# A mixture of experts in 32-token tiles, whose results TensorE adds onto the tokens in PSUM

## Chip, cores and metric
One core of one Trainium2 chip runs the whole program in one launch, in float32. The metric is device time in microseconds, the median of the timed runs; lower is better.

## Reference
Two layers over 256 latent tokens and 256 context tokens of width 1024. Layer one is a convolution module and a mixture of experts for 512 tokens, layer two windowed attention and a mixture of experts for the 256 latent tokens alone; then comes a final RMSNorm. The part that matters here:

```
# _route: sigmoid scores, the best group of 4 experts, in it the top 2 of 16 experts; weights sum to 1
gates = _route(h, router_w, router_b)                    # (256, 16), two entries per token
for e in range(16):
    act = silu(h @ w_gate[e]) * (h @ w_up[e])            # 1024 -> 512
    y = y + gates[:, e:e+1] * (act @ w_down[e])          # 512 -> 1024
x = x + g2 * y
out = rmsnorm(x, final_g)
```

## The kernel before
Each of 512 token-expert pairs of layer two gets a slot in a DRAM buffer `xs_d`, sorted by expert and padded to tiles of 64 slots. GpSimd scatters the token rows to their slots, then loads them back tile by tile, four tiles ahead. For each tile (a unit) TensorE transposes the rows, multiplies them by gate and up weights, transposes the activations and multiplies by the down weights; with 64 tokens to a tile, two halves of the output columns go to two groups of the array's columns. The weights of an expert, 6 MB, stand in one of three ring slots; SyncE refills a slot with gate and up once the last gate/up product on it is done, and with down once the last down product is. The number of units of each expert is only known on the chip, so each engine loops under conditions. VectorE multiplies the results by the modulation vector, GpSimd stores them back to `xs_d`, and after the last store four gathers bring each token's two rows, which VectorE weighs and adds onto the residual.

Of the kernel before, what the change touches and what calls it, by code (L numbers as in the profile page):

```python
# [15 lines left out]
ALU = mybir.AluOpType  # L16
ACT = mybir.ActivationFunctionType
# [23 lines left out]
TILES = (64, 64)  # L41
# [19 lines left out]
def shape_constants():  # L61

    i = np.arange(P)
    ident = np.eye(P)
    before = (i[:, None] < i[None, :]) * 1.0
    ones = np.ones((P, P))
    mask = np.zeros((P, NX, 2 * SEQ))
    for b in range(NX):
        mask[:, b, :SEQ] = np.where(np.abs(b * P + i[:, None] - np.arange(SEQ)[None, :]) <= WINDOW, 0.0, -BIG)
    inv = np.power(np.float32(THETA), -np.arange(ROPE_PAIRS, dtype=np.float32) / np.float32(ROPE_PAIRS))  # L70
    tok = np.arange(SEQ)
    ang = np.stack([(tok // GRID_W).astype(np.float32)[:, None] * inv,
                    (tok % GRID_W).astype(np.float32)[:, None] * inv], axis=1)
    cos, sin = np.cos(ang), np.sin(ang)
    rope = np.concatenate([np.stack([cos, cos], 2).reshape(SEQ, HD),
                           np.stack([-sin, sin], 2).reshape(SEQ, HD)], axis=1)
    rope = rope.reshape(NX, P, 2 * HD).transpose(1, 0, 2)
    down = np.concatenate([np.broadcast_to(NE - np.arange(NE), (P, NE)),
                           np.broadcast_to(NG - np.arange(NG), (P, NG))], axis=1)
    stack = (i[:, None] % 32 == np.arange(NE)[None, :]) * 1.0  # L80
    small = np.concatenate([ident, before, ones, rope.reshape(P, -1), down, stack], axis=1)
    return small.astype(np.float32), mask.reshape(P, -1).astype(np.float32)
# [19 lines left out]
def backbone(nc, x, c, ctx_in, c_ctx, w_mod, b_mod, norm1_g, norm2_g, w_pw1, b_pw1, w_dw, b_dw, ln_g, ln_b,  # L102
# [9 lines left out]
    with es:  # L112
# [14 lines left out]
        small = sb("small", [P, 3 * P + NX * 2 * HD + 2 * NE + NG])  # L127
# [4 lines left out]
        stack4 = small[:, 3 * P + NX * 2 * HD + NE + NG:]  # L132
# [98 lines left out]
        fin_b = Vb[:, 7, :]  # L231

        G1n, B2n, A2n, n2n = (Vb[:, i, :] for i in range(4))
        G2y = prod[:, 1, :]
# [31 lines left out]
        xs_zero_src, xs_zero = sem("xs_zero_src"), sem("xs_zero")  # L266
# [12 lines left out]
        y_ready_m, y_out = sems("y_ready_m"), [sems(f"y_out{l}_", XB) for l in L]  # L279
# [165 lines left out]
        def _(pool):  # L445
# [9 lines left out]
            credits = [signal for signal in (v_ready, *y_ready_m)]  # L455
# [48 lines left out]
            nc.gpsimd.memset(zrow, 0.0).then_inc(xs_zero_src, 1)  # L504
            pool.wait_ge(xs_zero_src, 1)
# [3 lines left out]
            def moe_rows(l):  # L509
# [20 lines left out]
                def unit(i, b):  # L530
                    with pool.If(i * XB + (b + XB) < total + 2):
                        wait_count(x_ready[l], i * XB + (b + 1))
                        load_rows(b, pool.snap(i * (XB * tile) + (b + XB) * tile))
                    if not isinstance(i, int) or i or b:
                        prev = (b - 1) % XB
                        wait_count(y_ready_m[l], i * XB + (b + CREDIT))
                        store_rows(Y[prev], pool.snap(i * (XB * tile) + (b - 1) * tile), y_out[l][prev])
                        pool.reg_add(stored[prev], stored[prev], 16 * g)
# [4 lines left out]
                units(pool, l, unit)  # L543
                wait_count(gu_ps[l], total)
                if l == 0:
                    for r in range(2):
                        pool.dma_start(G2b[r], row(mod_d[2, r, D:2 * D], P)).then_inc(vec_in, 16)
                else:
                    pool.dma_start(fin_b, row(final_g, P)).then_inc(fin_in, 16)
                wait_count(y_ready_m[l], total + CREDIT)  # L550
                store_rows(Y_last, pool.snap(total * tile - tile), y_last_out)
                for b in range(XB):
                    wait_count(y_out[l][b], pool.snap(stored[b]))
                pool.wait_ge(y_last_out, 16 * (GRP[0] + l * GRP[1]))

                for t in range(nt):
                    for k in range(2):
                        pool.indirect_dma_start(comb[2 * t + k], None, xs_d[0:ROWS, :],
                                                bass.IndirectOffsetOnAxis(ap=slot[:, k, t:t + 1].bitcast(mybir.dt.uint32), axis=0)).then_inc(got[t + l * k * NX], 16)
# [4 lines left out]
            for h in range(GRP[1]):  # L564
                part = slice(h * TILES[1], (h + 1) * TILES[1])
                pool.dma_start(G2y[part, :], row(mod_d[5, 0, D + h * HALF:D + (h + 1) * HALF], TILES[1])).then_inc(fin_in, 16)
# [4 lines left out]
        def _(act):  # L571
# [88 lines left out]
            def moe_act(l):  # L660
                act.wait_ge(routed, l + 1)
                g = GRP[l]

                def unit(i, b):
                    act.wait_ge(gu_ps[l], i * XB + (b + 1))
                    nc.scalar.activation(H[l], bank[0][:, 0:F // g], ACT.Silu).then_inc(silu_done[l], 1)  # L666
                    if l == 0 and (not isinstance(i, int) or i or b):
                        act.wait_ge(d_ps[l], i * XB + b)
                        prev, stores = (b - 1) % XB, i if b else i - 1
                        if not isinstance(stores, int) or stores > 0:  # L670
                            act.wait_ge(y_out[l][prev], stores * (16 * g))
                        nc.scalar.activation(Y[prev][:, 0:D // g], bank[2][:, 0:D // g], ACT.Copy).then_inc(y_ready_m[l], 1)  # L672
# [75 lines left out]

            for t in range(NX):
                n = NT + NX + t  # L750
                for half in range(2):
                    cols = slice(half * HALF, (half + 1) * HALF)
                    act.wait_ge(comb_done, NT + 2 * t + half + 1)
                    nc.scalar.activation(comb[2 * t + 1][:, cols], xr[:, t, cols], ACT.Square, accum_out=ssq_h[:, half, t:t + 1]).then_inc(ssq2_done, 1)
                    if half == 0:
                        act.wait_ge(ssq2_done, 3 * n + 1)
                        nc.scalar.activation(ssq[:, t:t + 1], ssq_h[:, 0, t:t + 1], ACT.Identity, bias=eps_t[:, 0:1], scale=1.0 / D).then_inc(ssq2_done, 1)
                act.wait_ge(ssq2_done, 3 * n + 3)
                nc.scalar.activation(rstd[:, t:t + 1], ssq_h[:, 1, t:t + 1], ACT.Sqrt, bias=ssq[:, t:t + 1], scale=1.0 / D).then_inc(sqrt_done, 1)
# [3 lines left out]
        def _(pe):  # L763
# [158 lines left out]

            def moe(l):
                pe.wait_ge(routed, l + 1)
                pe.reg_mov(at_unit, 0)
# [3 lines left out]
                def unit(slot, down_slot, down_use):  # L929
# [5 lines left out]
                    if down_use is not None:  # L935
                        pe.wait_ge(d_in[down_slot], 16 * down_use)
# [7 lines left out]
                def expert(e, r, use, prev_use):  # L944
# [4 lines left out]
                    unit(slot, prev_slot, prev_use)  # L949
                    with pe.If(n > 0):  # L950
# [15 lines left out]
                last_slot = RING[l][(NE - 1) % SLOTS]  # L966
                pe.wait_ge(d_in[last_slot], 16 * (USES[l][last_slot] + (NE - 1) // SLOTS + 1))
# [3 lines left out]
                nc.tensor.transpose(bank[6][:, 0:P], ident, ident).then_inc(moe_done, 1)  # L971
                pe.wait_ge(y_ready_m[l], u + CREDIT)

# [76 lines left out]
        def _(dve):  # L1050
# [200 lines left out]

            def moe_dve(l):
# [13 lines left out]
                def unit(i, b):  # L1266
# [7 lines left out]
                    if l == 1 and (not isinstance(i, int) or i or b):  # L1274
                        dve.wait_ge(d_ps[l], i * XB + b)
                        prev, stores = (b - 1) % XB, i if b else i - 1
                        if not isinstance(stores, int) or stores > 0:
                            dve.wait_ge(y_out[l][prev], stores * (16 * GRP[l]))
                        V_.tensor_tensor(Y[prev], bank[2][:, :], G2y, ALU.mult).then_inc(y_ready_m[l], 1)  # L1279
# [6 lines left out]
                if l == 1:  # L1286
                    dve.wait_ge(d_ps[l], total)
                    V_.tensor_tensor(Y_last, bank[2][:, :], G2y, ALU.mult).then_inc(y_ready_m[l], 1)
# [91 lines left out]
            dve.wait_ge(fin_in, 32)  # L1380
            moe_dve(1)
            for t in range(NX):
                dve.wait_ge(got[t], 48)
                step(V_.scalar_tensor_tensor(xr[:, t, :], comb[2 * t], wt[:, 0, t:t + 1], xr[:, t, :], ALU.mult, ALU.add))
                dve.wait_ge(got[NX + t], 48)
                for half in range(2):
                    cols = slice(half * HALF, (half + 1) * HALF)
                    V_.scalar_tensor_tensor(xr[:, t, cols], comb[2 * t + 1][:, cols], wt[:, 1, t:t + 1], xr[:, t, cols], ALU.mult, ALU.add).then_inc(comb_done, 1)
            dve.wait_ge(fin_in, 48)
            for t in range(NX):  # L1390
                dve.wait_ge(sqrt_done, 1 + NT + t + 1)
                step(V_.reciprocal(rstd[:, t:t + 1], rstd[:, t:t + 1]))
                V_.scalar_tensor_tensor(xr[:, t, :], xr[:, t, :], rstd[:, t:t + 1], fin_b, ALU.mult, ALU.mult).then_inc(out_ready, 1)
# [21 lines left out]
```

## Time and profile before

| | us |
|---|---|
| median of 3 runs | 1105.95 (1105.14 to 1106.15) |
| profiled execution | 1103.71 |
| its span in the trace | 1102.1 |

| engine | busy us | share of span |
|---|---|---|
| PE (TensorE matmul) | 894.4 | 81% |
| PEld (TensorE weight load) | 363.2 | 33% |
| DVE (VectorE) | 392.9 | 36% |
| ACT (ScalarE) | 228.4 | 21% |
| POOL (GpSimd) | 213.9 | 19% |

The span in 40 equal slices of 27.6 us; digits are busy tenths, PEclk the granted TensorE clock in tenths, GB/s what the 16 DMA engines moved. Layer two's routing and experts are the last eleven or so slices.

```profile
PE   3999999699328799999998099898719999787781
DVE  1297878646401111112111334782331212111113
PEclk9899999799659999999999599999859999998996
DMA  9989765992776999668999804503465889999964
GB/s 362 353 365 393 302 270 228 413 414 76 308 280 237 411 404 420 230 236 353 405 420 446 292 6 172 229 1 153 178 253 214 315 351 420 422 420 422 422 281 152
```

### The profile page before, as it was taken

The numbers are of one execution on the slowest core, as the hardware profiler recorded it, in microseconds if no ns is written. First come the engines' busy times: TensorE is split into PE (matmuls) and PEld (weight loads), VectorE is DVE, ScalarE is ACT, GpSimd is POOL, SyncE is SP. The second block draws the span as 40 slices with busy tenths as digits, with TensorE's granted clock in tenths as the row PEclk, the third lists the DMA queues.
The fourth block names the chain that finished last, engine by engine and source line by source line (L and its number), as shares of the span: only waits on it lengthen the run. The fifth ranks groups of instructions, "written<-read, shape, count | busy, mean of one in ns | idle before, by whom it ended". The sixth has DMA issues, their size and how long they took to land.

```text
span 1102.1 us, 11055 instructions
## 1 busy us (share of the span) xinstructions
PE 894.4 (81%) x3878; PEld 363.2 (33%) x3879; DVE 392.9 (36%) x816; ACT 228.4 (21%) x443; POOL 213.9 (19%) x272
## 2 busy tenths in 40 slices
PE   3999999699328799999998099898719999787781
PEld 2543433244202233333332044564313333222220
DVE  1297878646401111112111334782331212111113
ACT  3154444411200000000000241683300000000001
POOL 0186767400030011111110400000020111011002
PEclk9899999799659999999999599999859999998996
DMA  9989765992776999668999804503465889999964
GB/s 362 353 365 393 302 270 228 413 414 76 308 280 237 411 404 420 230 236 353 405 420 446 292 6 172 229 1 153 178 253 214 315 351 420 422 420 422 422 281 152
DMA packets 58444, 331.45 MB, mean 301 GB/s; under 512 B 5551, under 2 KB 13791, under 8 KB 29598
## 3 DMA queue, kind: packets, MB, share of 16 engines
q1 hardware_dynamic: 42272, 278.41, 62.8%
q0 software_dynamic: 15616, 51.92, 12.6%
q8 instruction: 28, 0.46, 0.2%
q10 hardware_dynamic: 510, 0.51, 0.1%
q14 instruction: 18, 0.15, 0.0%
HBM read 304.00 MB, written 26.90 MB: 300 GB/s over the span
## 4 chain that ended last, share of the span: by engine, by line
PE 58%; DMA 26%; DVE 5%; issue 4%; ACT 4%; POOL 2%; SPq 1%; POOLq 0%; DVEq 0%; ACTq 0%
DMA W<-in_moe_w_up 22%; PE bank L898 15%; PE bank L822 10%; PE bank L859 8%; PE bank L910 7%; PE bank L990 5%; PE bank L838 2%; PE bank L767 2%; PE bank L1022 2%; PE bank L1039 2%; POOL P L489 1%; DMA W<-xs_d,slot 1%; ACT W L729 1%; DMA P<-xs_d 1%; POOL xs_d L516 1%
## 5 line engine op out<-in xcount | busy, mean ns | idle before, releaser
L898 PE MATMUL bank<-W,P 128*64 128x512 f32 x1280 | 302.5, 628 | 47.5 <-DMA W<-in_moe_w_up 33.1
L898 PEld LDWEIGHTS bank<-W,P 128*64 128x64 f32 x1280 | 93.8, 144 | 227.4 <-issue 222.3
L1257 DVE COPY P<-bank 128x512 f32<-128x512 f32 x42 | 29.1, 692 | 346.2 <-PE bank L767 346.2
L910 PE MATMUL bank<-W,P 128*64 128x512 f32 x640 | 146.1, 598 | 1.8 <-DVE E L1279 1.2
L528 POOL DMA_DIRECT2D xs_d<-E x76 | 40.6, 535 | 458.8 <-ACT E L672 236.4
L822 PE MATMUL bank<-W 128*128 128x512 f32 x256 | 114.0, 605 | 1.6 <-DVE W L1096 1.6
L489 POOL TENSOR_TENSOR P<-P,prod 128x512 f32<-128x512 f32 x80 | 101.8, 1272 | 51.8 <-ACT prod L617 40.9
L666 ACT ACTIVATE P<-bank 128x256 f32<-128x256 f32 x40 | 15.4, 384 | 393.3 <-PE bank L898 393.3
L1131 DVE SCALAR_TENSOR_TENSOR bank<-vpad,par,bank 128x512 f32<-128x512 f32 x144 | 96.1, 748 | 0.0
L859 PE MATMUL bank<-W,P 128*128 128x512 f32 x192 | 85.4, 607 | 6.6 <-ACT P L633 5.9
L767 PE MATMUL bank<-small,P 128*128 128x128 f32 x248 | 48.7, 307 | 47.0 <-DVE P L1263 43.6
L822 PEld LDWEIGHTS bank<-W 128*128 128x128 f32 x256 | 48.9, 193 | 65.9 <-issue 65.9
L910 PEld LDWEIGHTS bank<-W,P 128*64 128x64 f32 x640 | 42.8, 136 | 76.7 <-issue 76.7
L767 PEld LDWEIGHTS bank<-small,P 128*128 128x128 f32 x248 | 30.9, 164 | 111.0 <-issue 63.3
L617 ACT ACTIVATE prod<-vpad,par 128x512 f32<-128x512 f32 x80 | 56.0, 719 | 34.8 <-POOL P L489 34.8
L990 PE MATMUL bank<-W,P 128*128 128x512 f32 x128 | 57.5, 609 | 1.7 <-ACT P L593 1.7
L859 PEld LDWEIGHTS bank<-W,P 128*128 128x128 f32 x192 | 37.3, 195 | 54.2 <-issue 51.7
L1273 DVE COPY P<-bank 128x256 f32<-128x256 f32 x40 | 17.0, 425 | 94.7 <-PE bank L767 94.7
L1263 DVE COPY P<-P 128x512 f32<-128x512 f32 x44 | 27.4, 622 | 35.2 <-DMA P<-xs_d 35.2
L516 POOL DMA_INDIRECT xs_d<-P,slot x4 | 3.9, 987 | 182.9 <-DVE slot L1249 181.9
L990 PEld LDWEIGHTS bank<-W,P 128*128 128x128 f32 x128 | 24.8, 196 | 31.9 <-issue 31.9
L838 PE MATMUL bank<-W,cs 128*32 128x512 f32 x288 | 32.5, 594 | 0.0
(230 smaller groups left out, 689.2 us busy)
## 6 DMA issues: line engine op xcount, KB each, us to landing
W<-in_moe_w_gate SPq DMA_DIRECT2D x32, 2048.0 KB, 11.0
W<-in_moe_w_up SPq DMA_DIRECT2D x32, 2048.0 KB, 15.5
W<-in_moe_w_down SPq DMA_DIRECT2D x32, 2048.0 KB, 13.9
W<-in_w_mod SPq DMA_DIRECT2D x16, 2048.0 KB, 11.8
W<-in_w_mod SPq DMA_DIRECT2D x12, 1024.0 KB, 16.0
P<-xs_d POOLq DMA_DIRECT2D x44, 256.0 KB, 7.1
xs_d<-E POOLq DMA_DIRECT2D x76, 128.0 KB, 6.0
xs_d<-prod POOLq DMA_DIRECT2D x1, 8704.0 KB, 43.7
```

The lines of the kernel that those rows point to most:

```text
L489: nc.gpsimd.tensor_tensor(u[:, m, :], u[:, m, :], prod[:, n % PB, :], ALU.add).then_inc(prod_added, 1)
L528: pool.dma_start(xs_d[bass.ds(at, tile), h * D // g:(h + 1) * D // g], src[h * tile:(h + 1) * tile, 0:D // g]).then_inc(signal, 16)
L617: nc.scalar.activation(to.rearrange("p (s t) -> p s t", s=2), vpad[:, m % 2, :, k:k + SEQ], ACT.Copy, scale=wdw[:, k, m:m + 1]).then_inc(p ...
L767: last = nc.tensor.transpose(dst[:, i * P:(i + 1) * P], src, ident)
L822: last = nc.tensor.matmul(bank[b][:, :], pw1[m // 2][:, j, half, m % 2 * P:(m % 2 + 1) * P], hT0[:, j, :], start=(n == 0), stop=(n == KD - 1))
L838: last = nc.tensor.matmul(bank[0][32 * g:32 * g + 32, :], c_wide[m][q], modk_w[m % 2][q][:, g * HALF:(g + 1) * HALF], start=(m == 0 and q ...
L859: last = nc.tensor.matmul(bank[2 * t + half][:, :], lhs[:, j, t * P:(t + 1) * P], rhs[:, j, half * HALF:(half + 1) * HALF], start=(j == 0) ...
L898: last = nc.tensor.matmul(bank[0][TILES[l] * h:TILES[l] * (h + 1), 0:2 * F // g].rearrange("p (u f) -> p u f", u=2), xt[:, j, q, :], gu_w[ ...
L910: last = nc.tensor.matmul(bank[2][TILES[l] * h:TILES[l] * (h + 1), 0:D // g], ht[:, j, q, :], d_w[slot][:, n * q + j, h * D // g:(h + 1) * ...
L990: last = nc.tensor.matmul(bank[b][:, :], hT1[:, j, t * P:(t + 1) * P], wqkv[:, j, cols * HALF:(cols + 1) * HALF], start=(j == 0), stop=(j ...
L1131: conv.then(V_.scalar_tensor_tensor(to, tap, wdw[:, k, m:m + 1], to, ALU.mult, ALU.add))
L1257: V_.tensor_copy(XT[l].rearrange("p (j q t) -> p j q t", j=n, q=g), bank[4][:, 0:D // g].rearrange("p (j t q) -> p j q t", j=n, q=g)).then ...
```

## The change
Layer one keeps its tiles of 64. In layer two a tile holds 32 slots, and each product is spread over four groups of the array's columns with a quarter of the output columns each. The weight loads are laid out for four row groups, so that a piece of DRAM that is contiguous is 4 KB in place of 8 KB. Nothing of layer two's results is stored or gathered. Four PSUM banks (`acc`) hold the residual of the 256 tokens from the start, put there by products with the identity. VectorE builds for each unit a matrix `Am` (slot of the tile by token, the routing weight where the token sits in that slot, zero elsewhere) from rows of slot numbers and weights that were copied over all partitions once, and TensorE adds `Am`^T times the scaled unit result onto the banks, eight products of 32 contraction rows. The final norm reads the banks.

```diff
-TILES = (64, 64)
+TILES = (64, 32)
 
...
+    place = (i[:, None] % TILES[1]) * 1.0
+    small = np.concatenate([ident, before, ones, rope.reshape(P, -1), down, stack, place], axis=1)
     return small.astype(np.float32), mask.reshape(P, -1).astype(np.float32)
...
-        G2y = prod[:, 1, :]
+        GD = D // GRP[1]
+        G2y = prod[:, 1, 0:GD]
+        slot_rows, wt_rows = prod[:, 0, :], prod[:, 2, :]
+        slot_diag, wt_diag = E[:, 0:HALF], E[:, HALF:2 * HALF]
+        hits, Ym, Am = E[:, 0:HALF], E[:, 2 * HALF:2 * HALF + GD], E[:, 3 * HALF:3 * HALF + NX * P]
+        acc = [bank[1 + 2 * q] for q in range(GRP[1])]
+        ssq_q = stat[:, 0:NX, 0, 0:GRP[1]]
...
-                    if not isinstance(i, int) or i or b:
+                    if l == 0 and (not isinstance(i, int) or i or b):
                         prev = (b - 1) % XB
                         wait_count(y_ready_m[l], i * XB + (b + CREDIT))
-                        store_rows(Y[prev], pool.snap(i * (XB * tile) + (b - 1) * tile), y_out[l][prev])
+                        store_rows(Y[prev], pool.snap(i * (XB * tile) + (b - 1) * tile), y_out[prev])
...
+                if l == 1:
+                    return
...
+                if l == 1:
+                    act.wait_ge(rows_ps, 1)
+                    nc.scalar.activation(slot_rows, bank[5][:, :], ACT.Copy).then_inc(rows_copied, 1)
+                    act.wait_ge(rows_ps, 2)
+                    nc.scalar.activation(wt_rows, bank[7][:, :], ACT.Copy).then_inc(rows_copied, 1)
...
+            def root(t):
+                act.wait_ge(ssq_sum, t + 1)
+                nc.scalar.activation(rstd[:, t:t + 1], ssq[:, t:t + 1], ACT.Sqrt, bias=eps_t[:, 0:1], scale=1.0 / D).then_inc(sqrt_done, 1)
+
+            act.wait_ge(spread_ps, 2)
             for t in range(NX):
-                n = NT + NX + t
...
+                for q in range(GRP[1]):
+                    nc.scalar.activation(R[:, (t * GRP[1] + q) * GD:(t * GRP[1] + q + 1) * GD], acc[q][:, t * GD:(t + 1) * GD], ACT.Square, accum_out=ssq_q[:, t, q:q + 1]).then_inc(ssq2_done, 1)
+                    if t and q == 1:
+                        root(0)
+            root(1)
...
+            def keep_x(qs):
+                for q in qs:
+                    nc.tensor.matmul(acc[q][:, :].rearrange("p (t d) -> p t d", t=NX), ident, xr[:, 0:NX, q * GD:(q + 1) * GD], start=True, stop=False)
+
+            def spread(final=False):
+                tile = TILES[1]
+                for t in range(NX):
+                    for q in range(GRP[1]):
+                        grp = slice(tile * q, tile * (q + 1))
+                        last = nc.tensor.matmul(acc[q][:, t * GD:(t + 1) * GD], Am[grp, t * P:(t + 1) * P], Ym[grp, :], start=False, stop=final and t == NX - 1)
+                return last
+
             def moe(l):
                 pe.wait_ge(routed, l + 1)
+                if l == 1:
+                    pe.wait_ge(diag_ready, 1)
+                    nc.tensor.matmul(bank[5][:, :], ones, slot_diag, start=True, stop=True).then_inc(rows_ps, 1)
+                    nc.tensor.matmul(bank[7][:, :], ones, wt_diag, start=True, stop=True).then_inc(rows_ps, 1)
+                    pe.wait_ge(h2_ready, NT + NX)
+                    keep_x((0, 1))
+                    pe.wait_ge(rows_copied, 2)
+                    keep_x((2, 3))
                 pe.reg_mov(at_unit, 0)
                 pe.wait_ge(x_ready[l], 1)
                 x_T(l)
...
                     pe.wait_ge(x_ready[l], u + 2)
                     x_T(l)
                     if down_use is not None:
+                        if l == 1:
+                            pe.wait_ge(y_ready_m[l], u)
+                            pe.wait_ge(a_ready, u)
+                            spread()
                         pe.wait_ge(d_in[down_slot], 16 * down_use)
                         pe.wait_ge(ht_ready[l], u)
                         pe.wait_ge(y_ready_m[l], u)
...
                     n = pe.value_load(more[0:1, bass.ds(e, 1)], min_val=0, max_val=MAXJ[l] - 1)
                     pe.wait_ge(gu_in[slot], 32 * use)
                     unit(slot, prev_slot, prev_use)
+                    if TILES[l] == 32:
+                        with pe.If(n > 0):
+                            with pe.Fori(0, (MAXJ[l] + 1) // 3) as o:
+                                with pe.If(o * 3 < n):
+                                    with pe.Fori(0, 3) as j:
+                                        with pe.If(o * 3 + j < n):
+                                            unit(slot, slot, use)
+                        return
                     with pe.If(n > 0):
                         unit(slot, slot, use)
                         with pe.If(n > 1):
...
                         expert(i * SLOTS + (r + 1), r + 1, i + (before[new] + 1 + (r + 1) // SLOTS), i + (before[r] + 1))
                 u = pe.snap(at_unit)
                 last_slot = RING[l][(NE - 1) % SLOTS]
+                if l == 1:
+                    pe.wait_ge(y_ready_m[l], u)
+                    pe.wait_ge(a_ready, u)
+                    spread().then_inc(spread_ps, 1)
                 pe.wait_ge(d_in[last_slot], 16 * (USES[l][last_slot] + (NE - 1) // SLOTS + 1))
                 pe.wait_ge(ht_ready[l], u)
                 pe.wait_ge(y_ready_m[l], u)
                 down(l, last_slot)
-                nc.tensor.transpose(bank[6][:, 0:P], ident, ident).then_inc(moe_done, 1)
+                if l == 0:
+                    nc.tensor.transpose(bank[6][:, 0:P], ident, ident).then_inc(moe_done, 1)
                 pe.wait_ge(y_ready_m[l], u + CREDIT)
+                if l == 1:
+                    pe.wait_ge(a_ready, u + CREDIT)
+                    spread(True).then_inc(spread_ps, 1)
 
             pe.wait_ge(mod_row, 2)
             pe.wait_ge(pw2_in, 16)
...
+            def rows_over_partitions():
+                V_.memset(Ym, 0.0)
+                V_.memset(Am, 0.0)
+                for to, col in ((slot_diag, slot_f), (wt_diag, wt)):
+                    for k in range(2):
+                        for t in range(NX):
+                            n = k * NX + t
+                            last = V_.tensor_scalar(to[:, n * P:(n + 1) * P], ident, col[:, k, t:t + 1], None, ALU.mult)
+                last.then_inc(diag_ready, 1)
+                V_.tensor_copy(place[:, :], place0).then_inc(place_ready, 1)
+                dve.wait_ge(rows_copied, 2)
+
+            def find_hits(n):
+                dve.wait_ge(place_ready, n)
+                V_.scalar_tensor_tensor(hits, slot_rows, place[:, 0:1], wt_rows, ALU.is_equal, ALU.mult).then_inc(hits_ready, 1)
+
+            def join_hits(n):
+                dve.wait_ge(hits_ready, n)
+                V_.tensor_tensor(Am, hits[:, 0:NX * P], hits[:, NX * P:2 * NX * P], ALU.add).then_inc(a_ready, 1)
+                V_.tensor_scalar(place[:, :], place[:, :], float(TILES[1]), None, ALU.add).then_inc(place_ready, 1)
+
             def moe_dve(l):
 
                 def xt_copy():
...
                     dve.wait_ge(ht_ps[l], i * XB + (b + 1))
                     V_.tensor_copy(HT[l], bank[6][:, 0:F // GRP[l]]).then_inc(ht_ready[l], 1)
                     if l == 1 and (not isinstance(i, int) or i or b):
+                        find_hits(i * XB + b)
                         dve.wait_ge(d_ps[l], i * XB + b)
-                        prev, stores = (b - 1) % XB, i if b else i - 1
-                        if not isinstance(stores, int) or stores > 0:
-                            dve.wait_ge(y_out[l][prev], stores * (16 * GRP[l]))
-                        V_.tensor_tensor(Y[prev], bank[2][:, :], G2y, ALU.mult).then_inc(y_ready_m[l], 1)
+                        V_.tensor_tensor(Ym, bank[2][:, 0:GD], G2y, ALU.mult).then_inc(y_ready_m[l], 1)
+                        join_hits(i * XB + b)
 
                 x_copy(0, 0)
                 dve.wait_ge(xt_ps[l], 1)
...
                 x_copy(0, 1)
                 total = units(dve, l, unit)
                 if l == 1:
+                    find_hits(total)
+                    dve.wait_ge(spread_ps, 1)
+                    join_hits(total)
                     dve.wait_ge(d_ps[l], total)
-                    V_.tensor_tensor(Y_last, bank[2][:, :], G2y, ALU.mult).then_inc(y_ready_m[l], 1)
+                    V_.tensor_tensor(Ym, bank[2][:, 0:GD], G2y, ALU.mult).then_inc(y_ready_m[l], 1)
 
...
-            dve.wait_ge(fin_in, 32)
+            rows_over_partitions()
+            dve.wait_ge(fin_in, 16 * (GRP[1] + 1))
             moe_dve(1)
-            for t in range(NX):
-                dve.wait_ge(got[t], 48)
-                step(V_.scalar_tensor_tensor(xr[:, t, :], comb[2 * t], wt[:, 0, t:t + 1], xr[:, t, :], ALU.mult, ALU.add))
-                dve.wait_ge(got[NX + t], 48)
-                for half in range(2):
-                    cols = slice(half * HALF, (half + 1) * HALF)
-                    V_.scalar_tensor_tensor(xr[:, t, cols], comb[2 * t + 1][:, cols], wt[:, 1, t:t + 1], xr[:, t, cols], ALU.mult, ALU.add).then_inc(comb_done, 1)
-            dve.wait_ge(fin_in, 48)
-            for t in range(NX):
+            dve.wait_ge(spread_ps, 2)
+
+            def sum_squares(t):
+                dve.wait_ge(ssq2_done, 3 * (NT + NX) + GRP[1] * (t + 1))
+                V_.tensor_reduce(ssq[:, t:t + 1], ssq_q[:, t, :], AX.X, ALU.add).then_inc(ssq_sum, 1)
+
+            def scale_out(t):
                 dve.wait_ge(sqrt_done, 1 + NT + t + 1)
                 step(V_.reciprocal(rstd[:, t:t + 1], rstd[:, t:t + 1]))
-                V_.scalar_tensor_tensor(xr[:, t, :], xr[:, t, :], rstd[:, t:t + 1], fin_b, ALU.mult, ALU.mult).then_inc(out_ready, 1)
+                for q in range(GRP[1]):
+                    cols = slice(q * GD, (q + 1) * GD)
+                    dve.wait_ge(ssq2_done, 3 * (NT + NX) + GRP[1] + q + 1)
+                    last = V_.scalar_tensor_tensor(xr[:, t, cols], acc[q][:, t * GD:(t + 1) * GD], rstd[:, t:t + 1], fin_b[:, cols], ALU.mult, ALU.mult)
+                last.then_inc(out_ready, 1)
+
+            sum_squares(0)
+            scale_out(0)
+            sum_squares(1)
+            scale_out(1)
```

## Rows read from the trace of the kernel before

**Rows 1.** Stretches: length, busy (instructions) per engine, PEclk, DMA share, GB/s.
```profile
840.00:860.00 20.00, 20.00 (x96) 6.82 (x92) 4.14 (x8) 0.77 (x2) 1.65 (x3) 1.00 0.77 289
...
1020.00:1040.00 20.00, 15.50 (x67) 5.27 (x64) 3.20 (x7) 0.77 (x2) 1.62 (x3) 0.91 1.02 421
```

**Rows 2.** Groups by shape, from 785 us to the end.
```profile
L898 PE MATMUL bank<-W,P 128*64 128x512 f32 x576 | 139.3, 640 | 31.7 <-DMA W<-in_moe_w_up 27.4 <-issue 3.5 <-DVE P L1257 0.8
L910 PE MATMUL bank<-W,P 128*64 128x512 f32 x288 | 65.8, 598 | 1.2 <-DVE E L1279 1.2
```

**Rows 3.** Chain that ended last, its end: start us, us, what.
```profile
1030.50 15.55 DMA W<-in_moe_w_up
...
1046.49 15.06 DMA W<-in_moe_w_up
...
1061.67 8.58 PE bank L898 x32
...
1087.71 5.68 DMA W<-xs_d,slot
```

More of the change, by code:

```diff
@@ L80, in shape_constants @@
     stack = (i[:, None] % 32 == np.arange(NE)[None, :]) * 1.0
-    small = np.concatenate([ident, before, ones, rope.reshape(P, -1), down, stack], axis=1)
+    place = (i[:, None] % TILES[1]) * 1.0
+    small = np.concatenate([ident, before, ones, rope.reshape(P, -1), down, stack, place], axis=1)
     return small.astype(np.float32), mask.reshape(P, -1).astype(np.float32)
@@ L126, in backbone @@
         xr = sb("xr", [P, NT, D])
-        small = sb("small", [P, 3 * P + NX * 2 * HD + 2 * NE + NG])
+        small = sb("small", [P, 3 * P + NX * 2 * HD + 2 * NE + NG + 1])
         ident, before, ones = small[:, 0:P], small[:, P:2 * P], small[:, 2 * P:3 * P]
@@ L131, in backbone @@
         down_g = small[:, 3 * P + NX * 2 * HD + NE:3 * P + NX * 2 * HD + NE + NG]
-        stack4 = small[:, 3 * P + NX * 2 * HD + NE + NG:]
+        stack4 = small[:, 3 * P + NX * 2 * HD + NE + NG:3 * P + NX * 2 * HD + 2 * NE + NG]
+        place0 = small[:, 3 * P + NX * 2 * HD + 2 * NE + NG:]
+        place = sb("place", [P, 1])
         cT = sb("cT", [P, 2, KD])
@@ L230, in backbone @@
         oT = P2[:, 0:2048].rearrange("p (j t) -> p j t", j=KD)
-        fin_b = Vb[:, 7, :]
+        fin_b = vpad[:, :, :, :].rearrange("p a s t -> p (a s t)")[:, 0:D]
         G1n, B2n, A2n, n2n = (Vb[:, i, :] for i in range(4))
-        G2y = prod[:, 1, :]
+        GD = D // GRP[1]
[5 more added lines that the diff above has]
+        ssq_q = stat[:, 0:NX, 0, 0:GRP[1]]
         c_in, cs_zero, cs_ready = sem("c_in"), sem("cs_zero"), sem("cs_ready")
@@ L265, in backbone @@
         routed, scattered = sem("routed"), sem("scattered")
-        xs_zero_src, xs_zero = sem("xs_zero_src"), sem("xs_zero")
+        xs_zero = sem("xs_zero")
         L = range(2)
@@ L278, in backbone @@
         ht_ps, ht_ready = sems("ht_ps"), sems("ht_ready")
-        y_ready_m, y_out = sems("y_ready_m"), [sems(f"y_out{l}_", XB) for l in L]
+        y_ready_m, y_out = sems("y_ready_m"), sems("y_out", XB)
+        diag_ready, rows_ps, rows_copied = sem("diag_ready"), sem("rows_ps"), sem("rows_copied")
+        hits_ready, place_ready, a_ready = sem("hits_ready"), sem("place_ready"), sem("a_ready")
+        spread_ps, ssq_sum = sem("spread_ps"), sem("ssq_sum")
         y_last_out = sem("y_last_out")
@@ L453, in _ @@
                 nc.gpsimd.memset(cum[i][:, :], 0.0).then_inc(vpad_zero, 1)
-            credits = [signal for signal in (v_ready, *y_ready_m)]
+            credits = [signal for signal in (v_ready, *y_ready_m, a_ready)]
             for i, signal in enumerate(credits):
@@ L502, in _ @@
             pool.dma_start(b2b, row(b_pw2[0], P)).then_inc(vec_in, 16)
-            nc.gpsimd.memset(zrow, 0.0).then_inc(xs_zero_src, 1)
-            pool.wait_ge(xs_zero_src, 1)
+            nc.gpsimd.memset(zrow, 0.0).then_inc(vpad_zero, 1)
+            pool.wait_ge(vpad_zero, 6)
             pool.dma_start(xs_d[0:ROWS, :].rearrange("(p a) (b n) -> p (a b) n", p=P, n=HALF),
@@ L543, in moe_rows @@
                 units(pool, l, unit)
+                if l == 1:
+                    return
                 wait_count(gu_ps[l], total)
[L545 to L549, printed above, removed]
+                for r in range(2):
+                    pool.dma_start(G2b[r], row(mod_d[2, r, D:2 * D], P)).then_inc(vec_in, 16)
                 wait_count(y_ready_m[l], total + CREDIT)
@@ L552, in moe_rows @@
                 for b in range(XB):
-                    wait_count(y_out[l][b], pool.snap(stored[b]))
-                pool.wait_ge(y_last_out, 16 * (GRP[0] + l * GRP[1]))
+                    wait_count(y_out[b], pool.snap(stored[b]))
+                pool.wait_ge(y_last_out, 16 * GRP[0])
                 for t in range(nt):
@@ L558, in moe_rows @@
                         pool.indirect_dma_start(comb[2 * t + k], None, xs_d[0:ROWS, :],
-                                                bass.IndirectOffsetOnAxis(ap=slot[:, k, t:t + 1].bitcast(mybir.dt.uint32), axis=0)).then_inc(got[t + l * k * NX], 16)
+                                                bass.IndirectOffsetOnAxis(ap=slot[:, k, t:t + 1].bitcast(mybir.dt.uint32), axis=0)).then_inc(got[t], 16)
             moe_rows(0)
@@ L565, in _ @@
                 part = slice(h * TILES[1], (h + 1) * TILES[1])
-                pool.dma_start(G2y[part, :], row(mod_d[5, 0, D + h * HALF:D + (h + 1) * HALF], TILES[1])).then_inc(fin_in, 16)
+                pool.dma_start(G2y[part, :], row(mod_d[5, 0, D + h * GD:D + (h + 1) * GD], TILES[1])).then_inc(fin_in, 16)
+            pool.dma_start(fin_b, row(final_g, P)).then_inc(fin_in, 16)
             moe_rows(1)
@@ L670, in unit @@
                         if not isinstance(stores, int) or stores > 0:
-                            act.wait_ge(y_out[l][prev], stores * (16 * g))
+                            act.wait_ge(y_out[prev], stores * (16 * g))
                         nc.scalar.activation(Y[prev][:, 0:D // g], bank[2][:, 0:D // g], ACT.Copy).then_inc(y_ready_m[l], 1)
@@ L747, in _ @@
             moe_act(1)
+            def root(t):
+                act.wait_ge(ssq_sum, t + 1)
+                nc.scalar.activation(rstd[:, t:t + 1], ssq[:, t:t + 1], ACT.Sqrt, bias=eps_t[:, 0:1], scale=1.0 / D).then_inc(sqrt_done, 1)
+            act.wait_ge(spread_ps, 2)
             for t in range(NX):
-                n = NT + NX + t
-                for half in range(2):
-                    cols = slice(half * HALF, (half + 1) * HALF)
[L753 to L759, printed above, removed]
+                for q in range(GRP[1]):
[3 more added lines that the diff above has]
+            root(1)
         @block.tensor
@@ L1379, in _ @@
             route(1, NX)
-            dve.wait_ge(fin_in, 32)
+            rows_over_partitions()
+            dve.wait_ge(fin_in, 16 * (GRP[1] + 1))
             moe_dve(1)
-            for t in range(NX):
-                dve.wait_ge(got[t], 48)
-                step(V_.scalar_tensor_tensor(xr[:, t, :], comb[2 * t], wt[:, 0, t:t + 1], xr[:, t, :], ALU.mult, ALU.add))
-                dve.wait_ge(got[NX + t], 48)
-                for half in range(2):
-                    cols = slice(half * HALF, (half + 1) * HALF)
-                    V_.scalar_tensor_tensor(xr[:, t, cols], comb[2 * t + 1][:, cols], wt[:, 1, t:t + 1], xr[:, t, cols], ALU.mult, ALU.add).then_inc(comb_done, 1)
-            dve.wait_ge(fin_in, 48)
-            for t in range(NX):
+            dve.wait_ge(spread_ps, 2)
[3 more added lines that the diff above has]
+            def scale_out(t):
                 dve.wait_ge(sqrt_done, 1 + NT + t + 1)
                 step(V_.reciprocal(rstd[:, t:t + 1], rstd[:, t:t + 1]))
-                V_.scalar_tensor_tensor(xr[:, t, :], xr[:, t, :], rstd[:, t:t + 1], fin_b, ALU.mult, ALU.mult).then_inc(out_ready, 1)
+                for q in range(GRP[1]):
[7 more added lines that the diff above has]
+            scale_out(1)
 _INS = ["x", "c", "ctx", "c_ctx", "w_mod", "b_mod", "norm1_g", "norm2_g", "conv_w_pw1", "conv_b_pw1", "conv_w_dw",
```

## The prediction
> Layer two's experts have two limits. At first TensorE is full at clock 1.00 while the DMA moves only 289 GB/s; later the DMA is full at 421 GB/s and TensorE waits, 27.4 us in all, for up weights [rows 1, 2]. The up loads then go out 16.0 us apart [rows 3], though one expert's 6.29 MB need only 14.9 us at 421 GB/s: the rest is a unit's rows, 256 KB in and 256 KB out.
>
> A unit now costs TensorE 139.3/18 = 7.7 us for gate and up and 3.7 us for down (576 instructions are 18 units) [rows 2]. Four column groups halve that, less some issue cost: about 4.2 and 2.1 us. With transposes (0.7) and the spread (eight products of 256 columns, 3.5 us one after another, 0.9 to 1.3 if the four row groups run together) I estimate 8.2 us per unit. I guess 25 units, so 12.8 us per expert on the mean, under the DMA's period, which falls to about 15.4 us because the stores are gone and loads are halved. From the first refill, near 830 us, thirteen refills at 15.4 us plus some 8 us of early gaps bring the last up weights near 1036 us instead of 1061.6: minus 26 us.
>
> Behind the last up weights stand 40.5 us now, with the 8.58 us product, a down product for each of two units, store, gather (5.68) and combination [rows 3]. Afterwards: 4.5 gate/up, 2 x 2.1 down, 3 spreads of 1.1, 1.5 for transposes and copies, half a chance of a second unit (4), squares 4.5, root and scaling 2.2, output 3: about 27 us, so minus 13 us. The rows over partitions and the residual's products hide behind the scatter, or cost 1 us. Sum: minus 38 us from 1105.95, about 1068 us.
>
> The strongest way to the other side is that the four-way groups don't run together and the many short products on 32 rows cost as much as before, so that 26 units of 11 us or more, bound by TensorE, end near 1130 us.
>
> I predict 1068 us, 8 in 10 between 1052 and 1086; faster 0.95, within 0.2% 0.01, slower 0.04.

## The result and the profile after

The changed kernel took 1093.39 us (median of 4 runs, 1092.65 to 1094.98) beside 1106.05 us of the kernel before: ratio 0.9885, 95% interval 0.9866 to 0.9904, so 1.15% faster. The profiled execution's span went from 1102.1 to 1091.2 us. Forecast were 1068 us and a range of 1052 to 1086.

The stretches that answer to [rows 1], from the windows view of the changed kernel (same columns), with one stretch at the end more:

```profile
840.00:860.00 20.00, 17.89 (x295) 9.85 (x291) 6.68 (x21) 0.56 (x2) 1.07 (x2) 1.00 0.63 232
...
1020.00:1040.00 20.00, 16.07 (x230) 8.75 (x230) 5.73 (x19) 0.56 (x2) 1.07 (x2) 0.91 1.03 407
...
1060.00:1080.00 20.00, 17.40 (x278) 9.74 (x278) 6.42 (x20) 2.04 (x4) 0.00 (x0) 1.00 0.00 0
```

In the full stretch the DMA moves 407 GB/s, not 421, at a share of 1.03. And for the last 20 us of TensorE's work the DMA moves nothing: all weights are there, and TensorE is behind.

The groups by shape from 785 us on, answering to [rows 2]; L915 is gate and up, L927 down, L949 the spread:

```profile
L915 PE MATMUL bank<-W,P 128*32 128x256 f32 x1536 | 106.7, 438 | 60.3 <-DMA W<-in_moe_w_up 40.3 <-issue 19.4 <-DVE P L1335 0.5
...
L927 PE MATMUL bank<-W,P 128*32 128x256 f32 x768 | 46.4, 382 | 0.0
L949 PE MATMUL bank<-E 32*128 32x256 f32 x400 | 29.6, 411 | 2.8 <-DVE E L1327 2.3 <-DVE E L1368 0.5
```

1536 instructions of 64 to a unit are 24 units. The products are as cheap as hoped. What is new is "issue", idle time that no semaphore explains: 19.4 us in eight pauses, where [rows 2] have 3.5 in two. Three of the eight are not new in kind: 1.2 us ahead of and 2.3 us inside the first product of expert 2 (before the change 1.05 us ahead of it), and 3.1 us ahead of expert 5 (before the change 2.5), where the loop over experts, three to a pass, goes back to its start for the first time. The other five, 12.8 us, stand between the last unit of an expert with several units and the first of the next, as the timeline of the changed kernel (start, us, engine, line, operation, in brackets the idle time before it) shows at the end:

```profile
1003.35 5.38 PE L915 MATMUL bank<-W,P 128*32 128x256 f32 x64 [5.76 <-DMA W<-in_moe_w_up]
...
1022.66 5.35 PE L915 MATMUL bank<-W,P 128*32 128x256 f32 x64 [3.20 <-issue]
...
1034.77 0.40 PE L915 MATMUL bank<-W,P 128*32 128x256 f32 x4
...
1035.53 0.51 SPq L371 DMA_DIRECT2D W<-in_moe_w_up  x1
...
1035.46 1.15 PE L949 MATMUL bank<-E 32*128 32x256 f32 x16
...
1036.54 1.93 PE L927 MATMUL bank<-W,P 128*32 128x256 f32 x32
...
1038.40 0.33 PE L784 MATMUL bank<-small,P 128*128 128x128 f32 x1
...
1041.55 5.06 PE L915 MATMUL bank<-W,P 128*32 128x256 f32 x64 [2.81 <-issue]
...
1050.10 3.66 PE L915 MATMUL bank<-W,P 128*32 128x256 f32 x64
...
1060.09 3.66 PE L915 MATMUL bank<-W,P 128*32 128x256 f32 x64 [2.75 <-issue]
...
1080.30 1.15 PE L949 MATMUL bank<-E 32*128 32x256 f32 x16 [0.55 <-DVE E L1368]
```

The units of experts 13 to 16 begin at 1003.35, 1022.66, 1041.55 and 1060.09 us: about 18.9 us for two units. At full clock a unit takes 7.16 us from start to start: 3.59 for gate and up, 0.37 for transposes, 1.07 for the spread, 1.87 for down and 0.26 for the last transpose. The rest is the pause (3.20, 2.81, 2.75 us) and, behind the first two of them, a first product of 5.35 and 5.06 us instead of 3.66. The DMA needs only 15.74 us per expert. The last up weights were issued at 1035.53 and landed, at the 15.1 us that the page gives as the median, near 1050.6 us; TensorE took them up 9.5 us later, at 1060.09.

So two equal numbers hide two changes. The last up weights land 11 us earlier (1061.6 to 1050.6), which is the whole gain; half of that is there at the fourth refill, first of the kernel before, then of the changed one:

```profile
896.78 0.38 SPq L359 DMA_DIRECT2D W<-in_moe_w_gate  x1
```

```profile
891.23 0.38 SPq L371 DMA_DIRECT2D W<-in_moe_w_gate  x1
```

The rest comes as the refills follow each other at 15.74 us in place of 16.2 (gate loads at 949.07 and 965.27 us in the kernel before). And the time behind the last up weights is 40.6 us, as against 40.5 [rows 3]. There the removed stores, gathers and combination save some 11 us (from the end of the last down product to the end of the span 22.4 us before, 11.4 us now), and TensorE's lag and the last expert's second unit take them back.

### The profile page after: what moved, and what is told of

The parts are those of the page before. It is cut to its first block, busy times and chain, and to the rows that moved or that the text cites. A ratio compares the mean times of both kernels' runs of the same rounds, so it can differ in the third digit from the quotient of the medians.

```text
span 1091.2 us, 14974 instructions
## 1 busy us (share of the span) xinstructions
PE 877.3 (80%) x5691; PEld 395.4 (36%) x5692; DVE 403.6 (37%) x931; ACT 229.0 (21%) x457; POOL 195.1 (18%) x241
## 4 chain that ended last, share of the span: by engine, by line
PE 61%; DMA 22%; DVE 5%; issue 5%; ACT 4%; POOL 2%; SPq 1%; POOLq 0%; DVEq 0%; ACTq 0%
DMA W<-in_moe_w_up 19%; PE bank L915 16%; PE bank L839 10%; PE bank L876 8%; PE bank L927 7%; PE bank L1047 5%; PE bank L855 2%; PE bank L784 2%; PE bank L1079 2%; PE bank L1096 2%; PE bank L949 2%; POOL P L501 1%; POOL xs_d L528 1%; ACT W L746 1%; DMA P<-xs_d 1%
## 5 line engine op out<-in xcount | busy, mean ns | idle before, releaser
L915 PE MATMUL bank<-W,P 128*32 128x256 f32 (+1 forms) x2240 | 269.3, 494 | 74.9 <-DMA W<-in_moe_w_up 45.7
L915 PEld LDWEIGHTS bank<-W,P 128*32 128x32 f32 (+1 forms) x2240 | 104.4, 130 | 215.7 <-issue 189.3
L1335 DVE COPY P<-bank 128x256 f32<-128x256 f32 (+1 forms) x48 | 26.5, 553 | 318.0 <-PE bank L784 318.0
L927 PE MATMUL bank<-W,P 128*32 128x256 f32 (+1 forms) x1120 | 126.8, 450 | 0.6 <-DVE P L1351 0.6
L839 PE MATMUL bank<-W 128*128 128x512 f32 x256 | 114.0, 605 | 1.6 <-DVE W L1153 1.6
L683 ACT ACTIVATE P<-bank 128x128 f32<-128x128 f32 (+1 forms) x46 | 15.1, 329 | 408.6 <-PE bank L915 408.6
L784 PE MATMUL bank<-small,P 128*128 128x128 f32 x210 | 45.8, 309 | 30.6 <-DVE P L1341 28.0
L927 PEld LDWEIGHTS bank<-W,P 128*32 128x32 f32 (+1 forms) x1120 | 46.0, 118 | 62.5 <-issue 50.1
L536 POOL DMA_DIRECT2D P<-xs_d x50 | 27.6, 553 | 227.7 <-DVE P L1341 211.1
L540 POOL DMA_DIRECT2D xs_d<-E x42 | 22.2, 531 | 235.6 <-ACT E L689 234.5
L784 PEld LDWEIGHTS bank<-small,P 128*128 128x128 f32 x210 | 25.3, 156 | 86.6 <-issue 54.6
L1351 DVE COPY P<-bank 128x128 f32<-128x128 f32 (+1 forms) x46 | 16.3, 355 | 108.3 <-PE bank L784 108.3
L1341 DVE COPY P<-P 128x256 f32<-128x256 f32 (+1 forms) x50 | 22.4, 447 | 31.9 <-DMA P<-xs_d 31.9
## 6 DMA issues: line engine op xcount, KB each, us to landing
W<-in_moe_w_up SPq DMA_DIRECT2D x32, 2048.0 KB, 15.1
```

The costliest lines, as they stand in the source:

```text
L536: pool.dma_start(X[b][:, 0:D // g], xs_d[bass.ds(at, tile), :].rearrange("t (q c) -> (t q) c", q=g)).then_inc(x_landed[l][b], 16)
L784: last = nc.tensor.transpose(dst[:, i * P:(i + 1) * P], src, ident)
L839: last = nc.tensor.matmul(bank[b][:, :], pw1[m // 2][:, j, half, m % 2 * P:(m % 2 + 1) * P], hT0[:, j, :], start=(n == 0), stop=(n == KD - 1))
L915: last = nc.tensor.matmul(bank[0][TILES[l] * h:TILES[l] * (h + 1), 0:2 * F // g].rearrange("p (u f) -> p u f", u=2), xt[:, j, q, :], gu_w[ ...
L927: last = nc.tensor.matmul(bank[2][TILES[l] * h:TILES[l] * (h + 1), 0:D // g], ht[:, j, q, :], d_w[slot][:, n * q + j, h * D // g:(h + 1) * ...
L1335: V_.tensor_copy(XT[l].rearrange("p (j q t) -> p j q t", j=n, q=g), bank[4][:, 0:D // g].rearrange("p (j t q) -> p j q t", j=n, q=g)).then ...
```

## Experiments

**1. The further units of an expert in conditions, not loops.** The kernel before wrote four copies of the unit per expert; the change writes two, the second in two nested loops.

```diff
-                    if TILES[l] == 32:
-                        with pe.If(n > 0):
-                            with pe.Fori(0, (MAXJ[l] + 1) // 3) as o:
...
-                        return
                     with pe.If(n > 0):
                         unit(slot, slot, use)
                         with pe.If(n > 1):
...
```

> The changed kernel with one edit: TensorE walks an expert's further units in nested conditions, as the kernel before did, and not in two nested loops. Main theory: what ate the gain is TensorE's pauses of 2 to 3.2 us that follow each expert of more than one unit, with the lower clock behind them (5.1 to 5.4 us for a gate/up product in place of 3.66). Without them the last experts (two units, 14.4 us) fit into the DMA's 15.7 us, the last product starts within 2 us after its up weights landed (now 9.5 us), and refills four and five go out some 5 us earlier: about 1080 us, between 1076 and 1084. Rival: the pauses belong to the longer instruction stream as such, or TensorE is bound by its units anyway: 1092 to 1096 us, pauses as long as now or longer.

It took 1158.38 us, ratio 1.0456 (1.0423 to 1.0489) to the kernel before, 65 us slower than the changed kernel. TensorE's waits from 800 us on:

```profile
PE bank L915 <- issue: 110.6, 19, 13.9
```

Both ranges missed. The main theory's remedy failed; of the rival the sign held, as the pauses are longer than before, but not its 1092 to 1096 us. The page's rows of the queues point to why, first of the changed kernel, then of this one:

```profile
q8 instruction: 28, 0.46, 0.2%
```

```profile
q8 instruction: 80, 1.31, 0.5%
```

From 820 to 1090 us this queue moves 7 packets in the changed kernel and in the one before, and 48 here. The loop makes five passes of three experts each. In the changed kernel all 7 packets come ahead of 900 us, in the first pass and at the start of the second, and none after; here they go on to the end. The four longest pauses, 11.2, 12.9, 12.2 and 13.9 us, stand ahead of experts 5, 8, 11 and 14, just where the loop over experts goes back to its start, and 2, 3, 3 and 4 packets move in them. A unit of 32 tokens has 230 records of matmuls and weight loads (64, 16, 32 and 3, each twice), one of 64 tokens 108. The loop over experts holds three experts: six copies or 1380 records in the changed kernel, twelve copies or 1296 in the kernel before, and twelve copies or 2760 here, and of these three only the last are fetched again in every pass. The Trainium skill, "Runtime: NRT & Kernel Launch", section "Instruction fetch mechanics", states 2048 instructions of instruction memory for TensorE, refilled in blocks of 16 KiB or 256 instructions, and a stall when a taken branch leads out of the current window of two pages. The trace agrees with the block (0.46 MB in 28 packets is 16.4 KB each), and with the size so far as 1380 records fit and 2376 (experiment 4) don't. It does not agree with the window of two pages: in the changed kernel the branch back over 1380 records, more than five blocks, brings no packet once the second pass is under way. That the branch waits for the packets is inferred from their standing together; no row names them as what ended the pause.

**2. Weight pieces of 8 KB.** The layout alone is put back. Layer two's products then meet the weight rows in another order than the reference, so this kernel gives other values with the same shapes and counts; it is used for its time alone.

```diff
-        wg_v = [w_gate[l].rearrange("e (h p j) f -> e p h (j f)", h=GRP[l], p=P) for l in L]
+        wg_v = [w_gate[l].rearrange("e (h p j) f -> e p h (j f)", h=2, p=P) for l in L]
...
```

> The changed kernel with one edit: layer two's and layer one's weight loads take contiguous DRAM pieces of 8 KB, as before the change, and not 4 KB in layer two; the expert products of layer two then meet the weight rows in another order than the reference, with the same shapes and counts. Theory of the piece size: the DMA's rate in the full stretch goes from 408 back to 421 GB/s and the spacing of the up loads from 15.74 to about 15.25 us. Main theory adds that TensorE's last four experts are behind the DMA in any case, so only the 3 to 4 us gained up to the first of them show: 1088 to 1091 us. Rival, the DMA's rate is the main loss: 1085 us or less. If pieces don't matter: 1093 us and 408 GB/s.

It took 1090.15 us, ratio 0.9857 (0.9833 to 0.9881). The rate is back:

```profile
940.00:980.00 40.00, 24.95 (x325) 12.48 (x317) 7.50 (x24) 0.83 (x3) 1.61 (x3) 0.82 1.01 420
```

420 GB/s against 408, and gate loads go out 15.3 us apart, not 15.74. The time moves by 3 us, as the main theory had it (the two intervals overlap, so the 3 us are likely and not certain); TensorE's last four experts begin at 998.70, 1018.01, 1036.93 and 1055.42 us, the first of them as its weights land, the last some 11 us behind them. The DMA's rate is a real loss, but not the main one.

**3. Both edits together.** The order of the weight rows is that of experiment 2.

> Both edits together: nested conditions in place of loops, and pieces of 8 KB in layer two. Main theory: with TensorE no longer behind, the DMA sets the end and its rate counts for all refills, so this adds 4 to 7 us to the gain of the first edit: about 1074 us. If the loops are not the cause: near the 8 KB edit alone, 1088 to 1092 us.

1156.02 us, ratio 1.045 (1.0426 to 1.0475). The 2.4 us to experiment 1 lie within both intervals: with TensorE held up by its code, no gain of the piece size shows. The 1074 us hung on the wrong remedy.

**4. 32-token tiles alone, four copies.** The kernel before with `TILES = (64, 32)` and what follows from it; stores and gathers stay.

> The kernel before with 32-token tiles in layer two alone: results still stored, gathered and combined, nested conditions as before, weight pieces of 4 KB. Main theory: a unit costs TensorE about 6.1 us (no spread), and the tiles help only by an earlier start of the refills and a shorter last product, while the tail of store, gather and combination stays near 22 us: about 1095 us, between 1090 and 1100. Rival, the spread is what brings the whole gain and the tiles nothing: 1104 us or more. Rival, the spread brings nothing: equal to the changed kernel with nested conditions, 1080 us or less.

1155.01 us, ratio 1.0454 (1.0418 to 1.0489), outside of every expectation: it has the code size of experiment 1 (twelve copies of 198 records, 2376) and its waits, 123.9 us of issue with 49 packets of instructions. It says nothing on tiles against spread, only that the pauses come without the spread too.

**5. One short loop.** Still two copies of the unit per expert, but two passes at most. No expert of these inputs has more than three units, so nothing is left out.

```diff
-                            with pe.Fori(0, (MAXJ[l] + 1) // 3) as o:
-                                with pe.If(o * 3 < n):
-                                    with pe.Fori(0, 3) as j:
-                                        with pe.If(o * 3 + j < n):
-                                            unit(slot, slot, use)
+                            with pe.Fori(0, 2) as j:
+                                with pe.If(j < n):
+                                    unit(slot, slot, use)
```

> The changed kernel with one edit: TensorE's two nested loops over an expert's further units (up to nine passes in two levels) become one loop of two passes, enough for these inputs, where no expert has more than three units; nothing is left out. The code has as many copies of a unit as in the changed kernel, so the queue that fetches instructions should again move 7 packets in this stage. Theory of the empty passes: the 2.7 to 3.2 us pauses after each expert of several units are branches over passes without work; they fall to 1 us or less, the clock falls less behind them, the last experts keep up with the DMA, and the time is about 1083 us, between 1078 and 1087. Rival: the pauses have another source (the jump to the next expert's code, the load of its count): they stay and the time is 1091 to 1095 us.

It took 1081.35 us, ratio 0.9778 (0.9752 to 0.9804), 12 us less than the changed kernel, with the same 7 packets of instructions. TensorE's waits from 800 us on, and the end of the chain:

```profile
PE bank L915 <- DMA W<-in_moe_w_up: 44.4, 9, 8.9
PE bank L915 <- issue: 7.0, 4, 2.7
```

```profile
1014.37 15.46 DMA W<-in_moe_w_up
...
1030.28 15.29 DMA W<-in_moe_w_up
...
1045.68 3.66 PE bank L915 x64
```

Issue falls from 19.4 to 7.0 us, of which 6.2 are the three pauses that have nothing to do with these loops (1.3, 2.2 and 2.7 us). The first products of experts 14 to 16 keep their 3.66 us, and the last expert is taken up 0.12 us after its weights landed.

The length of the pauses goes with the number of passes, inner and outer, that find nothing to do. An expert of two units leaves four such passes in the nested loops and waits 2.75 to 3.20 us; one of three units leaves three and waits 1.96 and 2.11 us. In the short loop it is one and none: 0.76 us, or less than the wait for the weights that hides it, and no pause. Fetches of code can't be the reason for the three late pauses, ahead of experts 14 to 16, as no packet of instructions moves after 900 us in either kernel. So the empty passes were the pauses; whether a pass costs by its branches or by the nesting of the loops was not taken apart.

**6. 32-token tiles alone, with the change's loops.** Experiment 4 with the nested loops.

> The kernel before with 32-token tiles in layer two and TensorE's nested loops as in the changed kernel; results still stored, gathered and combined, no spread. The code of three experts has six copies of a unit as in the changed kernel, so the instruction queue should move about 7 packets in the stage, not 49, and the 15 long pauses should be gone. Theory that both parts of the change bring something: the up loads land as in the changed kernel or up to 5 us later (256 KB per unit of rows), a two-unit expert costs TensorE 16 us and keeps up, and the tail after TensorE's last product stays 22 us in place of 10: 1091 to 1099 us. Rival, the spread brings the whole gain: 1104 us or more. Rival, the tiles bring it all: 1091 us or less, as the spread's 1.07 us per unit eats what the shorter tail saves.

1097.63 us, ratio 0.9919 (0.9893 to 0.9946); the instruction queue moves 6 packets and issue is 21.7 us. Both rivals fall outside: the tiles alone bring 0.8%, and the spread something between nothing and 0.8% more; as the two intervals touch (0.9893 to 0.9946 and 0.9866 to 0.9904), a gain of its own isn't shown. In the profiled execution, at 1103.54 us the slowest of the five, the last up weights were issued at 1039.33 us, 7.2 us ahead of the kernel before, where the changed kernel had 11.0. Its end, in the timeline:

```profile
1075.71 3.39 PE L911 MATMUL bank<-W,P 128*32 128x256 f32 x32 [2.77 <-issue]
...
1079.14 0.42 DVE L1297 TENSOR_TENSOR P<-bank,prod 128x256 f32<-128x256 f32 x1 [5.54 <-PE bank L911]
...
1086.24 0.98 POOL L559 DMA_INDIRECT W<-xs_d,slot  x1 [0.30 <-issue]
...
1097.40 1.83 SPq L441 DMA_DIRECT2D result<-xr  x2
```

From the last down product to the end of the span (1101.9) are 22.8 us, as in the kernel before.

## Why the prediction had the direction right and the size wrong

**Main cause.** The changed kernel is 1.15% faster because its weight refills run 11 us ahead: 5.5 us at the fourth refill, since smaller tiles free the ring slots sooner, and the rest because a refill then takes 15.74 us in place of 16.2: 6.42 MB with its rows at 408 GB/s, where the stores and the larger loads of rows had made it 6.81 MB at 421. It is no faster than that because at the end TensorE, and no longer the DMA, set the pace. After each expert of more than one unit it paused 2 to 3.2 us in empty passes of its nested loops over units. Two units then took 18.9 us against the DMA's 15.74, and TensorE stood 9.5 us behind the last weights. With the two loops shortened to one of two passes, the same products took 1081.35 us in place of 1093.39 (0.9778 against 0.9885 of the kernel before), TensorE's unexplained idle time fell from 19.4 to 7.0 us, and the last weights were used 0.12 us after they landed. So the pauses are 12 of the 25 us between forecast and measurement. The other half are sizes: with the short loop the last up weights still land at 1045.6 us, forecast 1036, and 32.4 us follow, forecast 27.

**A unit's cost on TensorE: right.** I had put 8.2 us: 4.2 for gate and up, 2.1 for down, 0.9 to 1.3 for the spread, 0.7 for transposes. At full clock 3.59, 1.87, 1.07 and 0.63 were measured, 7.16 us. On the mean over the stage gate and up took 4.4 us (106.7 us for 24 units), as the first product behind a wait for weights mostly ran at a lower clock, 5.1 to 6.4 us; 8.2 us is close to that. Four products on four groups of columns do run together, and so do the four row groups of the spread: one after another its eight products would take some 3.6 us, an estimate from layer one's whole-array products (114.0 us for 256 records of 512 columns; the spread is 16 records of 256). I guessed 25 units, and there were 24.

**"12.8 us per expert on the mean, under the DMA's period", so that the DMA sets the end: the step that failed.** It left out what the control flow between units costs, which the diff showed as loops of up to nine passes and no row of the kernel before could price, and it took a mean where the order counts. Experts 2 and 3 have three units each, experts 13 to 16 two each, and the nine between them one. The DMA can't use TensorE's slack in the middle, and at the end TensorE has two units per expert. Without pauses 14.3 us would have fitted into 15.74; with pause and slower first product (18.9 us) they didn't.

**Last up weights at 1036 us: 14.6 us too early.** They landed near 1050.6. The forecast's own terms, 830 us, thirteen refills of 15.4 and 8 us of gaps, add up to 1038, so 2 us were lost in the sum. The DMA's period was 15.74 us and not 15.4, though most of those experts had one unit: the pieces of 4 KB bring 408 GB/s in place of 421. With pieces of 8 KB the rate was 420 GB/s and the kernel took 1090.15 us, 3 us less. That term was mis-sized by some 4 us over thirteen refills. The early gaps were put at 8 us and are 18 (from the first refill at 827.8 to 1050.6 are 223 us, of which thirteen periods are 205): the three-unit experts 2 and 3 hold back refills two and three, 25 and 24 us apart, with their own pauses of 2.1 and 2.0 us in it.

**The time behind the last up weights: 27 us forecast, 40.6 measured.** Its parts were right: from the last down product to the end 11.4 us in place of 22.4, since nothing is stored, gathered or combined; and with the last expert's second unit counted in full, not by half, the 27 us are 31, as measured from the first product on the last weights. But 9.5 us of lag stand ahead of that, which I didn't have. With the short loop this time is 32.4 us.

**Tiles or spread.** I had added both gains up. With stores and gathers kept and 32-token tiles alone the kernel took 1097.63 us, so the tiles bring 0.8% and the spread between nothing and 0.8% more, though it cuts 11 us from the tail. A likely reason is that it costs TensorE 1.07 us per unit, just where TensorE sets the pace; what it brings once the empty passes are gone, no run shows.

**The strongest way to the other side,** four-way groups that don't run together, did not come about. A run shows another way there, which the prediction didn't name: with the 32-token unit written in the old form, four copies per expert in conditions, the kernel took 1158.38 us, 4.6% more than the kernel before.

## What to carry to other kernels

Price the control flow between the pieces of work, not the pieces alone: count the passes a loop makes without work, and the instructions in the body that must stay in the engine's instruction memory, since a unit with twice the instructions can cost more than the work it saves. Where stages trade the lead between a transfer and an engine, go through the units in order, not by their mean. And when a time behind the last transfer doesn't shrink although work was taken out of it, look at how far the engine already was behind when the transfer ended.

## What the runs showed of the hardware

- **A loop body that is too long is fetched again in each pass.** With twelve copies of a unit of 230 records (matmuls and weight loads) in the loop over experts the instruction queue moved 48 packets of 16.4 KB in 270 us of the stage and TensorE idled 110.6 us, 11 to 14 us at each return to the loop's start; with six copies, 7 packets, none after the start of the second pass, and 19.4 us. The Trainium skill, "Runtime: NRT & Kernel Launch", section "Instruction fetch mechanics", gives such stalls as one reason why kernels prefer full unrolling where possible; here, where the loop over experts stayed, more copies in it cost 65 us.
- **Empty loop passes cost microseconds on TensorE.** The pause from a two-unit expert to the next, with four passes that find nothing to do, was 2.75 to 3.20 us; with three such passes 1.96 and 2.11 us; with one 0.76 us where it can be seen; with none there was no pause.
- **A pause can cost clock as well.** The first gate and up product after pauses of 2.81 and 3.20 us took 5.06 and 5.35 us, after one of 2.75 us 3.66, but with the short loop after one of 2.73 us 5.15; the granted clock was 0.90 from 1022.7 to 1041.5 us, with pause and slow product in it, and 1.00 from 1060.1 to 1076.1.
- **4 KB pieces load more slowly than 8 KB ones,** 408 against 420 GB/s, with the layout of the weight loads as the only edit.
- **The residual's products keep the clock up for the first unit, if little time lies between.** They end 1.4 us ahead of its transposes, and its gate and up product took 3.66 us at a granted clock of 1.00; with the four-copy form 3.0 us lay between, and it took 6.35 us at 0.57. With 32-token tiles and no such products, 15.7 us of idle time lay ahead, and it took 6.18 us at 0.58.
